# Plain instead of split output weights in the second layer of a two-layer transformer kernel

**Trace summary.** One profiled execution on the slowest core, in us unless ns is written; L12 is line 12 of the kernel. 1 busy time (PEld: TensorE's weight loads), 2 busy tenths in 40 slices (PEclk: granted clock), 3 DMA queues, 4 the chain that ended last, 5 costly groups with the idle time before them and its releaser, 6 DMA issues.

```text
span 2327.4 us, 33365 instructions
## 1 busy us (share of the span) xinstructions
PE 2120.9 (91%) x14368; PEld 1480.6 (64%) x14368; DVE 1133.3 (49%) x1775; ACT 844.5 (36%) x1258; POOL 44.0 (2%) x76
## 2 busy tenths in 40 slices
PE   9999999989899999966665689999999999999998
PEld 5865743423233787533232348888988888888887
DVE  5645541212121777311010128768877677667765
ACT  4436321111111556200000026545665465456544
POOL 0022000000000011000000000000000000000000
PEclk9999999999999999978878899999999999999999
DMA  8376689999999553999999995454444554364442
GB/s 351 121 319 253 253 329 425 427 428 428 427 428 425 199 224 146 377 427 426 427 427 427 427 422 201 148 207 180 177 183 172 195 192 181 136 229 188 158 175 88
DMA packets 66979, 660.69 MB, mean 284 GB/s; under 512 B 7505, under 2 KB 10577, under 8 KB 21137
## 3 DMA queue, kind: packets, MB, share of 16 engines
q1 hardware_dynamic: 66832, 658.57, 69.9%
HBM read 657.49 MB, written 1.05 MB: 283 GB/s over the span
## 4 chain that ended last, share of the span: by engine, by line
PE 68%; DMA 25%; DVE 3%; ACT 2%; issue 1%; SPq 0%; DVEq 0%; ACTq 0%
PE ps L972 20%; PE ps L978 11%; PE ps L1477 11%; DMA ring_top<-in_exp_up 6%; DMA ring<-in_exp_up 5%; PE ps L943 5%; PE ps L944 5%; PE ps L945 5%; DMA ring_top<-in_exp_gate 4%; DMA ring<-in_exp_down 3%; DMA ring_top<-in_exp_down 3%; PE ps L998 2%; DMA ring<-in_exp_gate 1%; PE ps L1470 1%; DMA ring<-in_ada_w 1%; DMA ring<-in_ffn_w 1%
## 5 line engine op out<-in xcount | busy, mean ns | idle before, releaser
L1477 PE MATMUL ps<-ring,arena 128*32 128x256 f32 (+1 forms) x1632 | 220.3, 529 | 64.0 <-DMA ring<-in_exp_up 35.2
L2814 DVE TENSOR_TENSOR h_buf<-h_buf,ps 128x512 f32<-128x512 f32 (+1 forms) x32 | 17.7, 554 | 487.0 <-PE ps L1477 475.1
L1477 PE MATMUL ps<-ring_top,arena 128*32 128x256 f32 (+1 forms) x1328 | 161.2, 501 | 58.4 <-DMA ring_top<-in_exp_up 27.9
L1477 PEld LDWEIGHTS ps<-ring,arena 128*32 128x32 f32 (+1 forms) x1632 | 81.5, 135 | 200.4 <-issue 113.6
L491 DVE TENSOR_TENSOR ring_r<-ring,ring_r 128x2048 fp32r<-128x2048 f32 (+4 forms) x92 | 177.7, 1967 | 50.5 <-ACT ring_r L483 50.3
L972 PE MATMUL ps<-h_buf_r,ring_r 128*128 128x512 f32 x800 | 190.1, 391 | 1.7 <-DVE h_buf_r L765 1.7
L972 PEld LDWEIGHTS ps<-h_buf_r,ring_r 128*128 128x128 f32 x800 | 148.1, 188 | 31.4 <-issue 2.1
L1477 PEld LDWEIGHTS ps<-ring_top,arena 128*32 128x32 f32 (+1 forms) x1328 | 60.9, 130 | 155.4 <-issue 81.8
L972 PE MATMUL ps<-h_buf_r,ring_top_r 128*128 128x512 f32 x608 | 146.2, 392 | 2.9 <-DVE h_buf_r L765 2.9
L483 ACT ACTIVATE ring_r<-ring 128x2048 fp32r<-128x2048 f32 (+4 forms) x92 | 147.4, 1643 | 1.2 <-DMA ring<-in_ffn_w 1.2
L491 DVE TENSOR_TENSOR ring_top_r<-ring_top,ring_top_r 128x2048 fp32r<-128x2048 f32 (+3 forms) x59 | 123.3, 2125 | 49.5 <-ACT ring_top_r L483 49.5
(11 more groups left out here) (398 smaller groups left out, 4096.6 us busy)
## 6 DMA issues: line engine op xcount, KB each, us to landing
ring<-in_exp_gate SPq DMA_DIRECT2D x35, 2048.0 KB, 28.2
ring<-in_exp_down SPq DMA_DIRECT2D x35, 2048.0 KB, 30.4
ring<-in_exp_up SPq DMA_DIRECT2D x34, 2048.0 KB, 30.1
ring_top<-in_exp_gate SPq DMA_DIRECT2D x29, 2048.0 KB, 29.3
ring<-in_ffn_w SPq DMA_DIRECT2D x50, 1024.0 KB, 6.9
ring_top<-in_exp_up SPq DMA_DIRECT2D x24, 2048.0 KB, 30.5
ring_top<-in_exp_down SPq DMA_DIRECT2D x24, 2048.0 KB, 28.3
ring_top<-in_ffn_w SPq DMA_DIRECT2D x38, 1024.0 KB, 6.9
```

The source lines that it names most:

```text
L1477: mm = pe.matmul(out, stationary, slot(c)[:, at:at + width], start=start, stop=stop)
```

**Starting point.**

| | before |
|---|---|
| median of three runs | 2329.16 us (2328.37 to 2330.15) |
| profiled execution: own time / span | 2329.61 us / 2327.4 us |
| TensorE busy | 2120.9 us (91%) |
| VectorE / ScalarE busy | 1133.3 us (49%) / 844.5 us (36%) |
| bytes moved | 660.69 MB, mean 284 GB/s |
| chain that ended last | PE 68%, DMA 25%, DVE 3%, ACT 2% |
| split products of layer two's merge (L943, L944, L945; 128x128 weights, 256 columns) | 192 |
| plain fp32 products of the same shape in the window 860 to 1030 us (L1109, L1110) | 6 |

**Task.**

```python
def merge(ya, yb, yc, yd):
    y = jnp.concatenate([ya, yb, yc, yd], axis=-1)
    y = rms_norm(y.reshape(bn, m, 16, 64), head_g.reshape(16, 64))
    y = y * head_scale[:, None]
    return y.reshape(bn, m, 1024) @ w_out          # 1024 x 1024, fp32

x = x + g1 * merge(...)
x = x + g2 * expert_choice_ffn(rms_norm(x, norm2_g) * (1 + sc2) + sh2, router_w, wg, wu, wd)
# 16 experts, each picks 32 tokens; gate, up and down are 1024 x 1024 each
```

**Change tried.** The second layer's `w_out` is loaded as two plain chunks with one slot each and is not split; neither are the scaled head outputs, which ScalarE writes as fp32 into `h_buf`. TensorE makes one plain fp32 product where it made three. VectorE's and ScalarE's splitting of that matrix and of `y` goes in layer two. As `w_out` leaves two more slots to the experts, the queue issues five ring chunks of experts (before: three) ahead of the waits for the homes. Layer one stays as it was.

```diff
-            stream(("w_out", l), HALVED, HALVED)
+            stream(("w_out", l), *[PLAIN if l else HALVED] * 2)
...
-                        if l and e == 0 and c == 4:
+                        if l and (e, c) == (1, 0):
                             sp.wait_ge(sem("fourier_done"), 2 + before("fourier_done", 1))
                             load_expert_home(1, 8)
                             sp.wait_ge(sem("d_pv"), len(units(1)) + before("d_pv", 1))
...
                 def mix_product(d, k):
                     at = 512 * k + P * (d % 4)
+                    if l:
+                        mm = pe.matmul(ps[:, MIX_BANKS[d], 0:width], slot(n + d // 4)[:, at:at + P], h_buf[:, k, 0:width],
+                                       start=k == 0, stop=k == KT - 1)
+                        release(mm)
+                        if k == KT - 1:
+                            mm.then_inc(sem("mix_out"), 1)
+                        return
                     mm = exact(ps[:, MIX_BANKS[d], 0:width], half_cols(halves(chunk_at["w_out", l] + d // 4), at, at + P),
...
-                        pe.wait_ge(sem("y_rest"), k + 1 + before("y_rest", l))
+                        pe.wait_ge(sem("y_t" if l else "y_rest"), k + 1 + before("y_t", l))
...
-                    if l and u + 4 in range(len(todo), len(todo) + 3):
-                        halve_lead(act, chunk_at["w_out", l], u + 4 - len(todo))
...
-                    act.activation(out_lead[:, k, 0:width], ps[:, Y_BANKS[k], 0:width], ACT.Copy,
+                    act.activation((h_buf if l else out_lead)[:, k, 0:width], ps[:, Y_BANKS[k], 0:width], ACT.Copy,
                                    scale=head_gain(l)[:, k:k + 1]).then_inc(sem("y_t"), 1)
...
                     y_norm(l, 1)
-                    y_rests(l, (0, 1))
                     y_norm(l, 2)
-                    y_rests(l, (2, 3))
                     y_norm(l, 3)
-                    y_rests(l, range(4, KT))
```

More of the change, by code:

```diff
@@ L421, in build @@
                 parts_of[chunk_at["w_in", l] + c] = 2
-        parts_of[chunk_at["w_out", 1] + 1] = 2
         for l in range(LAYERS):
@@ L427, in build @@
         steps_of = list(parts_of)
-        for l in range(LAYERS):
-            steps_of[chunk_at["w_out", l]] = 4
+        steps_of[chunk_at["w_out", 0]] = 4
         home_of = {chunk_at[name, l] + c: (name, l, c) for name, l, c in HOMES}
@@ L1280, in first_products @@
                     for k in tiles_:
-                        if k == 0:
+                        if k == 0 and l:
+                            chunk(n)
+                        elif k == 0:
                             halved_chunk(n)
-                        pe.wait_ge(sem("y_rest"), k + 1 + before("y_rest", l))
+                        pe.wait_ge(sem("y_t" if l else "y_rest"), k + 1 + before("y_t", l))
                         for d in range(2):
@@ L1298, in merge @@
                     if k >= 6:
-                        pe.wait_ge(sem("y_rest"), k - 5 + before("y_rest", l))
+                        pe.wait_ge(sem("y_t" if l else "y_rest"), k - 5 + before("y_t", l))
                     for t in range(tiles):
@@ L1309, in merge @@
                     for k in range(KT):
-                        if d == 4 and k * parts_of[n + 1] % KT == 0:
-                            halved_chunk(n + 1, k * parts_of[n + 1] // KT)
+                        if d == 4 and k == 0 and l:
+                            chunk(n + 1)
+                        elif d == 4 and k == 0:
+                            halved_chunk(n + 1)
                         mix_product(d, k)
@@ L2006, in attention_d @@
                         y_squares(l, u // 2)
-                    if l and u == 1:
-                        halve_lead(act, chunk_at["w_out", l], 3)
                     if u + 1 < len(todo):
@@ L2359, in _ @@
                     lead_of_y(l, range(2, KT))
-                halve_lead(act, chunk_at["w_out", l] + 1)
+                if l == 0:
+                    halve_lead(act, chunk_at["w_out", l] + 1)
                 norm_squares(act, 2 * l + 1, ("mix_added", before("mix_added", l), 1))
@@ L2597, in attention_c @@
                     read_qk_t(l, 1, (2 + j,))
-                    if l:
-                        halve_rest(dve, chunk_at["w_out", l], j)
                 d_maximum(l, 0)
@@ L2635, in attention_d @@
                         ada_group({1: 2, 7: 3, 14: 4}[u])
-                    if l and u in (2, 4):
-                        halve_rest(dve, chunk_at["w_out", l], 1 + u // 2)
                     if l == 0 and u in (3, 5, 7):
@@ L2683, in merge @@
                 tiles = 4 if l == 0 else 2
-                n = chunk_at["w_out", l] + 1
-                halve_rest(dve, n, 0)
+                if l == 0:
+                    halve_rest(dve, chunk_at["w_out", l] + 1)
                 i, streams = 2 * l + 1, tiles // 2
                 for d in range(KT):
-                    if d == 2 and parts_of[n] == 2:
-                        halve_rest(dve, n, 1)
                     if d >= 2:
@@ L3368, in host_layout @@
                          for l in range(LAYERS) for lo, hi in W_IN),
-        "w_out": in_order((in_halves if l and lo else in_order)([cols(a["w_out"][l], lo, lo + 512)])
+        "w_out": in_order(in_order([cols(a["w_out"][l], lo, lo + 512)])
                           for l in range(LAYERS) for lo in (0, 512)),
```

**After the run.** Change in run time: +0.48%.

The changed kernel is slower: 2339.53 us (six runs, 2339.09 to 2341.45) against 2328.76 us of the kernel before (six runs beside them), a ratio of 1.0048 with a 95% interval of 1.0036 to 1.0061, or 10.8 us more. The span of the profiled execution is 2337.9 us. Bytes moved are the same (660.69 MB); TensorE has 14304 instead of 14368 instructions.

What follows compares the result with a forecast made beforehand. Layer two's merge was taken as bound by TensorE, the expert stage behind it by transfers. Savings of 9.3 and 0.55 us less 0.5 us of gaps, taken as about 9.5 us, gave 2319.5 us, range 2316.5 to 2323.5.

Steps and rivals of the forecast that it cites:

- 64 plain ones ... 0.215 each, so 64 take 13.8 us: Layer two's merge: 192 split products taking 23.0 us become 64 plain ones taking 13.8 us, 9.3 us less.
- The way named for a slower kernel: Layer two's merge: plain products expose weight loads, 0.43 us each, 27.5 us in all, giving 2333.7 us; slower had chance 0.04.
- The freed slots gain nothing: Expert ring: two freed slots bring no gain; it refills before the first expert with the same chunks, about 7 us transfers idle.
- The expert stage passes on the merge's shift: Layer two's experts: a fixed stretch of transfers follows the first expert's start, so everything later moves forward about 9.5 us.
- The removed halving of 0.55 us: Layer two's attention: one ScalarE halving of 0.55 us lies on the chain of waits and goes.
- No gaps opened in the merge: Layer two's merge: about 0.5 us of new gaps were set against the gain, as TensorE may outrun ScalarE's scaled outputs.

**Why the prediction was wrong.**

The change was forecast to save about 9.5 us (its own terms, 9.3 + 0.55 - 0.5, make 9.35) and cost 10.8 us. The main cause of the slower time is a new wait: layer two's attention tables land behind one more 2 MB expert chunk, TensorE stands idle for them for 4.74 us and restarts at the low clock, which costs another 2.8 us. With only the tables moved back to their old place, the changed kernel took 2332.31 us instead of 2339.53 us, and its merge began 7.6 us sooner (186.20 instead of 193.76 us after a common origin in layer one). The second cause is the plain product itself, 4.6 us. Of the forecast's miss it is the larger part: 9.3 us saved were forecast and 4.6 us lost, 13.9 us apart, and the tables' 7.6 us were not forecast at all.

- **"64 plain ones ... 0.215 each, so 64 take 13.8 us".** This step failed. The row it rests on, two records of the plain 256-column line in 0.43 us, was taken for a pair of products; it is one product. The trace shows 128 instructions of 0.216 us for the 64 products, 0.432 us a product, against 0.36 us for three split ones. The merge went from 25.84 to 30.43 us: 64 x (0.432 - 0.360) = 4.6 us longer, not 9.3 us shorter. With the plain products alone put into the kernel before, the merge took 30.50 us, the first expert product came 4.5 us later and the kernel took 2332.31 us against 2329.34 us (ratio 1.0013, 1.0004 to 1.0021). The way named for a slower kernel, weight loads that no longer hide, had the right price, 0.43 us a product, by coincidence: an instruction with 512 columns takes 0.43 us where one with 256 takes 0.216 us, so the price follows the columns and not the weights.
- **What the prediction left out: the place of the tables.** This step failed too. It said of the two freed slots that they are "no gain of their own" and followed the homes (expert chunks with space of their own) and the ring, but not the small transfers in the same queue, whose delay it put at nothing. These are issued ahead of the first chunk that waits for the last slot of `w_in`. With two slots fewer for `w_out` that chunk is the sixth in line instead of the fourth, so two expert chunks (gate and up), issued at 849.7 and 850.1 us, are ahead of the tables, which are issued at 856.2 us, where there was one; the first table lands after 6.8 us instead of 2.0 us. One such chunk set ahead of the tables in the kernel before, and nothing else, made the table land after 8.1 us, left TensorE idle for 6.52 us and gave 2339.03 us (ratio 1.0037, 1.0023 to 1.0051). The second of the two chunks landed at 862.7 us and the table at 862.9 us. The Trainium skill ("DMA: Bandwidth & Descriptors", section on queues, rings and completion order) says that an engine consumes a ring's descriptors in ring order; these landing times agree.
- **The freed slots gain nothing.** This held. From the first expert product to the first feed-forward product the kernel before takes 437.2 us and the changed kernel with its tables early 437.2 us. The transfers only idle before the first expert: their share of the last 13.5 us is 0.60 where it was 0.98, and it is 0.60 with the tables early too, but 0.96 and 0.97 in the two kernels that kept the old slots (plain products alone, late tables alone).
- **The expert stage passes on the merge's shift.** This held, with the sign turned: 4.5 us at the first expert product are 4.5 us at the end of the span with plain products alone.
- **The removed halving of 0.55 us.** The direction held: in the changed kernel with its tables early the merge begins 1.1 us sooner than before. Of these, 0.3 us arise at the first product behind the tables (0.43 us instead of 0.70 us) and 0.8 us between there and the merge, where the halving was; no run takes the halving out alone, so that it makes all of the 0.8 us is not shown. No gaps opened in the merge (0.5 us were forecast).

Together, at the first expert product: tables 7.6, products 4.6, an earlier merge without the tables' delay -1.1, 11.1 us; measured 11.0 us (239.11 - 228.07). The first and the last term are differences between the same merge starts, so this sum had to come out; the independent figures are the 4.5 us of the plain products alone and the 8.0 us by which one chunk ahead of the tables delayed the merge of the kernel before. In this one execution the first expert's products then ran slowly (7.07 us against 5.39 us in the kernel before and in the three test kernels; granted clock 0.76 from 963.5 to 970.5 us), which adds 1.7 us, and 1.2 us come back behind the experts. Neither appears in the one profiled execution of the late tables alone or of the plain products alone; what brings them about stays open.

**What to carry to other kernels.**

Count a product's instructions before pricing it: divide the records of a line by the products that the program makes. In this kernel a plain fp32 product costs more TensorE time (0.432 us) than three fp32r ones (0.36 us), so leaving out a split is paid on TensorE and earns only what the splitting engines held up. And when a prefetch ring gains depth, look at every small transfer in the same queue: more prefetch ahead of a table that is needed at once can delay it by a whole chunk (here 4.8 us for 2 MB), so issue such tables ahead of the deeper prefetch.

**What the runs showed of the hardware that was not expected.**

A plain fp32 product with 128x128 weights and 256 columns is two instructions of 0.216 us at full clock, an fp32r product of the same shape one of 0.12 us. A standstill of TensorE costs more than itself: behind 4.74 us without work the first plain product took 1.22 us and the next three 0.85 us each (granted clock 0.50 from 863.0 to 866.6 us), where 0.43 us is the full-clock price, and twelve instructions took 5.92 instead of 5.15 us, together 2.8 us more.
